# Five more weight slots ahead of the output projection, and a later load of the residual rows

## The diff under test

It adds one slot to the ring (`RAW` 7), three slots in the buffers of the V pages (`q_at`, `S_at`, `S_at + 4 * UNIT`) that are open up to unit 8 of wo, and one in the turned weights of the sample attention (`r2_at + 4 * UNIT`), open up to the end of wo. `AT_Q` and the others are the units from which a slot is open. The eight slots of the other x half are first taken by unit 18 of wo, 13 before. `O_sb` moves, so that it is clear of the new slots. `x_own` lies where `q_at` does and its load now waits until unit 8 of wo is used. Three of the new slots share their semaphores with three others that are filled at other times.

```diff
-RAW, HI, EXTRA_HI = 6, 4, 2
+RAW, HI, EXTRA_HI = 7, 4, 2
...
-AT_QBLK = AT_KEYS + KEYS + 4
-AT_X_ZERO = U_WO + 13
+AT_Q = AT_KEYS + KEYS
+AT_S = AT_Q + 5
+AT_QBLK = AT_S + 2
+AT_X_ZERO = U_WO + 18
...
-EXTRA = X_ONE + KEYS + 1 + X_ZERO + 1 + 1 + 1 + 2
+EXTRA = X_ONE + KEYS + 5 + X_ZERO + 1 + 1 + 1 + 2
...
+    O_sb = nc.alloc_sbuf_tensor_at("O_sb", [DT, H * HD], F32, offset=r2_at)
...
-    O_sb = nc.alloc_sbuf_tensor_at("O_sb", [DT, H * HD], F32, offset=S_at)
...
-        [AT_X_ONE] * X_ONE + [AT_KEYS] * KEYS + [AT_QBLK] + [AT_X_ZERO] * X_ZERO + [AT_V, AT_U, AT_WM] + [AT_VT] * 2,
-        [U_WO - 1] * 3 + [U_UP - 1] * 2 + [UNITS] * (KEYS + 1) + limit_x + [UNITS] * 5)
...
+        [AT_X_ONE] * X_ONE + [AT_KEYS] * KEYS + [AT_Q, AT_S, AT_S, AT_QBLK, AT_QBLK + 1] + [AT_X_ZERO] * X_ZERO + [AT_V, AT_U, AT_WM] + [AT_VT] * 2,
+        [U_WO - 1] * 3 + [U_UP - 1] * 2 + [UNITS] * KEYS + [U_WO + PER_D - 1] * 3 + [UNITS, U_UP - 1] + limit_x + [UNITS] * 5)
+    SHARED = [(RAW + X_ONE + KEYS + 5 + X_ZERO, RAW, 3)]
...
-            elif u == AT_QBLK:
-
-                sp.wait_ge(pg_used, 2 * PAGES)
+            elif u == AT_Q:
+
+                sp.wait_ge(pg_used, PAGES + 13)
+            elif u == AT_S:
+
+                sp.wait_ge(sO_ready, 1)
...
         pl.dma_start(gpm[:], gpm_d.to_broadcast([M, D])).then_inc(gpm_landed, 16)
+        pool.wait_ge(w_used, U_WO + PER_D)
         pl.dma_start(x_own[:], xown).then_inc(res_landed, 16)
...
-                act.wait_ge(sO_ready, 1)
-                act.wait_ge(v_stored, 32)
+                act.wait_ge(o_ready, 2)
+                act.wait_ge(w_used, max(n for n in range(UNITS) if raw_at[slot_of[n]] == r2_at + 4 * UNIT) + 1)
...
         def s_values():
             act.wait_ge(sO_ready, 1)
+            act.wait_ge(v_stored, 32)
```

More of the change, by code:

```diff
@@ L223, in build @@
     gpm = sb("gpm", [M, D], at=a)
-    assert a[1] <= r2_end
+    assert a[1] <= r2_end and q_at + 4 * UNIT <= a[0] - 4 * D
     r3_at = top[0]
@@ L304, in build @@
         RAW,
-        [AT_X_ONE] * X_ONE + [AT_KEYS] * KEYS + [AT_QBLK] + [AT_X_ZERO] * X_ZERO + [AT_V, AT_U, AT_WM] + [AT_VT] * 2,
-        [U_WO - 1] * 3 + [U_UP - 1] * 2 + [UNITS] * (KEYS + 1) + limit_x + [UNITS] * 5)
-    times_filled = [slot_of[:u + 1].count(slot_of[u]) for u in range(UNITS)]
-    raw_at = ([raw_ring + 4 * UNIT * i for i in range(RAW)] + x_one + keys_at[:KEYS] + [qblk_at] + x_zero
+        [AT_X_ONE] * X_ONE + [AT_KEYS] * KEYS + [AT_Q, AT_S, AT_S, AT_QBLK, AT_QBLK + 1] + [AT_X_ZERO] * X_ZERO + [AT_V, AT_U, AT_WM] + [AT_VT] * 2,
+        [U_WO - 1] * 3 + [U_UP - 1] * 2 + [UNITS] * KEYS + [U_WO + PER_D - 1] * 3 + [UNITS, U_UP - 1] + limit_x + [UNITS] * 5)
+    SHARED = [(RAW + X_ONE + KEYS + 5 + X_ZERO, RAW, 3)]
+    sem_of = list(range(RAW + EXTRA))
+    for late, early, n in SHARED:
+        sem_of[late:late + n] = range(early, early + n)
+    sems = [sem_of[i] for i in slot_of]
+    times_filled = [sems[:u + 1].count(sems[u]) for u in range(UNITS)]
+    raw_at = ([raw_ring + 4 * UNIT * i for i in range(RAW)] + x_one + keys_at[:KEYS] + [q_at, S_at, S_at + 4 * UNIT, qblk_at, r2_at + 4 * UNIT] + x_zero
               + [keys_at[KEYS], u_at, wm_at, vT_at, vT_at + 4 * UNIT])
@@ L318, in sem @@
         return nc.alloc_semaphore(name)
-    w_landed = [sem(f"w_landed{i}") for i in range(RAW + EXTRA)]
+    landed = {i: sem(f"w_landed{i}") for i in sorted(set(sem_of))}
+    w_landed = [landed[i] for i in sem_of]
     w_hi, w_lo, w_used = sem("w_hi"), sem("w_lo"), sem("w_used")
```

## The program it belongs to

```
z = rmsnorm(x, g_pre_mix) @ w_in             # 2048 -> u, va, q, k, vb
u = gelu(u); va = rmsnorm(gelu(va), g_v_a)   # the gate (gMLP)
a_out = chunk_gmlp(u, va, w_s, b_s)
o = attend(q, k, vb, lam)                    # prompt: 512 keys; sample: 16 pages of 128 keys and new ones
b_out = rmsnorm(o, g_subln) * (1 - lam_init)
mix = concatenate([a_out, b_out]) @ w_out    # "wo", 2048 x 2048
h = x + rmsnorm(mix, g_post_mix)
up = rmsnorm(h, g_pre_ffn) @ w_up            # 2048 x 11264
c, new_hist = causal_dwconv(conv_hist, up, w_conv, b_conv)
gate, val = split(c, 2)
y = (gelu(gate) * val) @ w_down              # 5632 x 2048
return h + rmsnorm(y, g_post_ffn), k, vb, new_hist, va
```

## Baseline

| | |
|---|---|
| median of 3 timed runs | 876.87 us |
| lowest, highest | 842.23, 889.21 us |
| the profiled execution's own time | 840.37 us |
| span of its slowest core (core 2) | 838.2 us |
| PE / DVE / ACT busy, share of the span | 93% / 73% / 59% |
| mean of the DMA over the span | 267 GB/s |

### Its profile

One profiled execution on the slowest core, in us unless ns is written; L12 is line 12 of the kernel. 1 busy time (PEld: TensorE's weight loads), 2 busy tenths in 40 slices (PEclk: granted clock), 3 DMA queues, 4 the chain that ended last, 5 costly groups with the idle time before them and its releaser, 6 DMA issues.

```text
span 838.2 us, 11971 instructions; the slowest of 8 cores (826.1 to 838.2 us)
## 1 busy us (share of the span) xinstructions
PE 778.5 (93%) x4630; PEld 547.4 (65%) x4630; DVE 609.2 (73%) x834; ACT 495.4 (59%) x656; POOL 50.4 (6%) x64
## 2 busy tenths in 40 slices
PE   5999999999999998999899998999999999999994
PEld 5977776899899875766555554655555555665452
DVE  4875454434554445299999998999989999978784
ACT  5944463324232245368587777768677768867672
POOL 0133012200112000010000000000000000000000
PEclk9999999999999999999899999999999999999997
DMA  8848678824655287499999999999999999999981
GB/s 248 263 150 258 222 276 285 293 79 103 162 174 195 86 272 244 157 274 346 341 323 309 331 338 317 341 319 342 324 327 331 329 327 328 331 329 334 326 323 36
DMA packets 64197, 224.07 MB, mean 267 GB/s; under 512 B 8909, under 2 KB 9369, under 8 KB 63913
## 3 DMA queue, kind: packets, MB, share of 16 engines
q1 hardware_dynamic: 59197, 204.97, 74.9%
q0 software_dynamic: 4944, 18.35, 6.8%
HBM read 221.86 MB, written 1.43 MB: 266 GB/s over the span
## 4 chain that ended last, share of the span: by engine, by line
PE 49%; DMA 28%; DVE 14%; ACT 3%; SPq 3%; issue 2%; DVEq 0%; ACTq 0%
DMA out_hist<-up_sb 17%; DMA wraw<-in_wstream 10%; PE pb L1315 8%; PE pb L1317 8%; DVE wl L895 8%; PE pb L1316 8%; PE pb L1206 7%; PE pb L1208 7%; PE pb L1207 7%; DMA xr<-in_xall 1%; ACT wh L613 1%; DVE cvg L1093 1%; PE pb L1401 1%; DVE up_sb L1082 1%; PE pb L1341 1%
## 5 line engine op out<-in xcount | busy, mean ns | idle before, releaser
L895 DVE TENSOR_TENSOR wl<-wraw,wh 128x1024 fp32r<-128x1024 f32 x374 | 444.4, 1221 | 109.4 <-ACT wh L613 107.8
L613 ACT ACTIVATE wh<-wraw 128x1024 fp32r<-128x1024 f32 x374 | 377.8, 1052 | 120.0 <-DMA wraw<-in_wstream 52.5
L1206 PE MATMUL pb<-xh,wh 128*128 128x260 f32 x512 | 149.3, 292 | 12.4 <-DVE xl L880 9.8
L1315 PE MATMUL pb<-wh,hh 128*76 128x512 f32 x352 | 143.3, 407 | 6.0 <-DVE wl L895 4.5
L1207 PE MATMUL pb<-xl,wh 128*128 128x260 f32 x512 | 146.6, 286 | 0.0
L1208 PE MATMUL pb<-xh,wl 128*128 128x260 f32 x512 | 146.4, 286 | 0.0
L1316 PE MATMUL pb<-wh,hl 128*76 128x512 f32 x352 | 139.7, 397 | 0.0
L1317 PE MATMUL pb<-wl,hh 128*76 128x512 f32 x352 | 139.5, 396 | 0.0
L1206 PEld LDWEIGHTS pb<-xh,wh 128*128 128x128 f32 x512 | 98.0, 191 | 18.9 <-issue 13.6
L1207 PEld LDWEIGHTS pb<-xl,wh 128*128 128x128 f32 x512 | 98.4, 192 | 0.0
L1208 PEld LDWEIGHTS pb<-xh,wl 128*128 128x128 f32 x512 | 98.3, 192 | 0.0
(11 more groups left out here) (183 smaller groups left out, 694.6 us busy)
## 6 DMA issues: line engine op xcount, KB each, us to landing
wraw<-in_wstream SPq DMA_DIRECT2D x374, 512.0 KB, 16.5
xr<-in_xall SPq DMA_DIRECT2D x7, 524.0 KB, 14.4
wraw<-in_wstream SPq DMA_DIRECT2D x4, 256.0 KB, 5.8
out_hist<-up_sb SPq DMA_DIRECT2D x44, 4.0 KB
gpm<-in_gpm POOLq DMA_DIRECT2D x1, 608.0 KB, 12.1
x_own<-in_xown POOLq DMA_DIRECT2D x1, 608.0 KB, 15.1
gpf<-in_gpf SPq DMA_DIRECT2D x1, 608.0 KB
out_y<-y_sb SPq DMA_DIRECT2D x4, 152.0 KB
```

The costliest lines, as they stand in the source:

```text
L613: sc.activation(wh[hi_of[u]][:], wraw[slot_of[u]][:], ACT.Copy).then_inc(w_hi, 1)
L895: v.tensor_tensor(wl[slot_of[u]][:], wraw[slot_of[u]][:], wh[hi_of[u]][:].bitcast(F32), ALU.subtract).then_inc(w_lo, 1)
L1206: mm(out, whi, xhi, start=first, stop=False)
L1315: mm(out, xhi, whi, start=first, stop=False)
```

## Timing with the edit

Faster: a run takes 1.3% less time than it did.

The change took 831.01 us (median of 4 runs, 830.47 to 831.40). The ratio is 0.9871, with a 95% interval of 0.9853 to 0.9888: 10.9 us less, 1.3%. The profiled execution took 830.74 us, and its slowest core, core 3, has a span of 828.7 us.

What follows compares the result with a forecast made beforehand. The prediction held weight supply to bound the kernel behind the gate; 8.0 us of earlier transfer less 2.0 us gave 6 to 7 us off 842 us, so 835 us, range 828 to 874 us.

Steps and rivals of the forecast that it cites:

- Five more slots just there: From 325 to 355 us, five more units of wo land before 355 us: 5 x 1.60 = 8.0 us of transfer.
- the gate, the mix and wo end when they did: Engine work unchanged, so these stages keep their end times; the gain appears only later, where computing catches up with supply.
- 8 us of transfer fit into 16.5 us of idle time: From 325 to 355 us DMA is busy only 0.45, 16.5 us idle, so 8.0 us of added transfer fits.
- I take 1 us off: Between wo and up, loads run into full buffers and the shortest queue nearly runs dry: 1 us of gain lost.
- The reasoning from the queue: Shortest queue before, 9.8 us issue to landing, nearly runs dry with 8 us off; one more ring slot offsets 1.6 us.
- The feed-forward is held by the supply: Behind the gate weight supply limits: from 355 to 815 us DMA is busy 0.99 to 1.00 at 317 to 334 GB/s.
- The later x_own as a danger: Rival: x_own lands after wo's last rows, holding residual and feed-forward start some 10 us; about 850 us.
- 8.0 - 2.0: 8.0 us of transfer at the gate, less 1 us for the queue and 1 us for VectorE-limited stretches: 6 to 7 us.

## Review

### Why the direction was right and the size and the place were wrong

**The main cause.** Most of the gain, 7 of some 9 to 11 us, is made before the gate, between 44 and 160 us. The added ring slot is there for the whole kernel, and with it TensorE is busy for 114.2 of these 116 us in the mean of the cores, not 109.3 (core 2: 114.61, not 107.18), as ScalarE waits 15.5 us for weights there and not 26.1. Everything behind moves with it: the residual's first rows come 5.9 us earlier in the mean of the cores. A seventh ring slot used only for the units ahead of the gate's va gave 0.9914 of the time before, 7.2 us; all five slots used only from the gate on gave 0.9977, 1.9 us; the whole change, measured beside them, 0.9891, 9.1 us, and in the first comparison 0.9871, 10.9 us.

**"Five more slots just there."** The prediction took all five slots as slots at the gate, 1.6 us of transfer each, and let the gate, the mix and wo end when they did. This is the step that failed first: it counted the ring slot as a slot of the gate and put its effect on the earlier stages at nothing. The diff changes `RAW` for every unit. The chain of the kernel before named what a longer ring is worth in the early stages: four weight transfers of 5.5 to 12.0 us stood in it between 54 and 150 us, and ScalarE of core 2 waited 26.5 us for weights from 44 to 160 us. The prediction read the long pieces of the chain only from 438 us on. For the same reason "the gate, the mix and wo end when they did" was wrong: the residual's first rows, which follow wo, came 5.9 us earlier.

**"8 us of transfer fit into 16.5 us of idle time."** Right. The DMA share from 325 to 355 us rose from 0.45 to 0.78 on core 2, in part because computing ran earlier on it, and against a kernel with only the ring slot the four others were 3.9 units of 512 KB ahead at 355 us.

**"I take 1 us off" for the full slots between wo and up.** The prediction saw that loads run into full slots there, and this term of its sum was mis-sized: it is 5.5 us, not 1. Of the 3.9 units ahead at 405 us, 0.4 were left at 440 us: 3.5 units, 5.5 us at 333 GB/s, were given back by four slots alone. While the last rows of wo, the residual and its norm are made, TensorE frees few slots, and the slots there are the same but for one. A lead only fills them sooner. With the ring slot alone and with all five, core 0 issues its loads up to 401.1 us and the next at 410.3 us; with 15 to 17 us of transfers queued the DMA share from 405 to 420 us was 0.99, with 6.5 to 8.1 us queued 0.63. The reasoning from the queue was too kind: a load took 9.8 us to land at its shortest in the kernel before, but a load with nothing ahead of it takes 3.6 us, so only some 6 us could be taken off on core 2, and on cores 5 and 7, where the shortest was 5.0 to 5.1 us, some 1.5 us. The cores with the shortest queue were not looked at. The Trainium skill (DMA: Bandwidth & Descriptors, Anatomy of one DMA — SWDGE (gpsimd) path) says that the DMA engines do not wait on semaphores, as the wait stands at the issuing sequencer. These traces agree: the wait for a slot, 8.8 us at a stretch, stands in the SyncE queue, and the DMA engines work on what is queued and then go idle.

**"The feed-forward is held by the supply."** Right. The DMA share on core 0 is 1.00 from 440 to 780 us with and without the four slots, at 333 and 334 GB/s. The Trainium skill (DMA: Bandwidth & Descriptors, Specifications) puts the HBM limit of one core at about 358 GB/s; the traces stay under it, at 327 to 334 GB/s in these stretches. As the supply is the limit, what counts is how many units have landed when this stage begins, and that is what the slots at the gate hardly changed.

**The later x_own as a danger.** It did not come about. The prediction had it asked for some 20 us later; its load was issued 7.5 us later in the mean of the cores, at 367 to 371 us, and landed in 8.6 to 10.3 us, before in 12.7 to 15.3 us. The residual's rows, from 403.8 us on, followed as closely as before: 50.0 us from the last product that adds the sample's attention to the prompt's to the first of these rows, before 49.8 us.

**The sum.** The prediction wanted 6 to 7 us from the gate (its terms, 8.0 - 2.0, give 6.0; the 835 us take 7 off 842). The gate gave about 2 us, and 7 us came from where it had put none. That 835 us lay near the measured 831.0 us is luck, two errors of opposite sign; even so the forecast gain of 6 to 7 us stands against 10.9 us.

**What stays open.** The ring slot kept to the end gave no more than the one given up at the gate (827.73 and 827.96 us), so its value behind the gate is too small for these runs. The slots at the gate gave some 2 us, but their lead at 440 us, 0.4 units, is worth 0.6 us; whether the rest is real or lies in the intervals, some 1.2 us to either side for these runs, was not settled. In the profiled executions the mean span of the cores fell by 6.6 us (833.0 to 826.4) and that of the slowest by 9.5 us, as the spans lie closer together after (822.8 to 828.7 us, before 826.1 to 838.2). Why they do was not tried. That the lead is lost because the slots are full was read from the times of issue, the queue and the share, and not from a run with more slots between wo and up.

### What to carry to other kernels

A constant that sizes a ring acts at every stage that uses the ring: read the chain and the waits of each such stage, not only of the one that the other edits name. Data loaded ahead pays only if room stays for it up to the stage that is short of supply; where the slots fill up at a later barrier, count the units landed behind that barrier, on the core with the shortest queue. With one queue of loads in order, a single load aimed at a slot that frees late holds all that follow: one misplaced unit of 376 (the stream's length, not 378: 374 whole loads and two units in halves) cost 6.4 us.

### What the runs showed of the hardware

One kernel differs between comparisons by nearly as much as this change is worth: the kernel before took 841 to 842 us in the first comparison and 833 to 837 us on two chips later, and the change 830.5 to 831.4 and 825.0 to 826.4 us. The chip of the first comparison is not on record; that it was another, slower one is likely, not shown. From 440 to 690 us the cores moved 328.9 and 329.3 GB/s in the mean in the first comparison (the kernel before and the change), and 330.0 to 332.9 GB/s in the four variants with a profile on one of the later chips. So a gain is given as a ratio to the kernel before, measured beside it.

A 512 KB load landed 3.1 to 3.6 us after its issue at the shortest, where the queue had run empty, and 15 to 20 us after it when the queue was deep. With the engines at a share of 1.00 and 327 to 334 GB/s, each further load took 1.57 to 1.60 us.
